# Four 32-column fp32 tiles side by side for the layers between attention and the conv gates

**Trace summary.** How to read it: one execution, slowest core, us unless ns; L and a number is a source line. 1 busy time by engine, 2 the same in 40 slices (tenths; PEclk the granted TensorE clock), 3 DMA queues, 4 the chain that set the end, 5 groups by cost and what they waited for, 6 DMA issues and landing times.

```text
span 449.9 us, 5599 instructions; the slowest of 8 cores (429.0 to 449.9 us)
## 1 busy us (share of the span) xinstructions
PE 423.9 (94%) x2119; PEld 292.4 (65%) x2119; DVE 266.8 (59%) x437; ACT 194.0 (43%) x196; POOL 245.1 (54%) x162
## 2 busy tenths in 40 slices
PE   5999999997998897999999999999889899999997
PEld 4999976995996666667666666766555463333332
DVE  1674224999958999244699888877895822100000
ACT  3673256126117171756686767766661020010100
POOL 2335156848637777452479999999965900000000
PEclk9799999999899896999999999999998868888888
DMA  7999945622223994499999999999999999988910
GB/s 164 297 283 358 331 176 194 217 87 95 93 95 102 328 350 154 164 310 313 307 306 312 318 337 295 315 330 336 342 335 304 334 343 347 347 299 251 331 74 23
DMA packets 21161, 115.87 MB, mean 258 GB/s; under 512 B 2288, under 2 KB 5200, under 8 KB 8976
## 3 DMA queue, kind: packets, MB, share of 16 engines
q1 hardware_dynamic: 20848, 115.13, 78.3%
q10 hardware_dynamic: 288, 0.39, 0.3%
HBM read 115.25 MB, written 0.26 MB: 257 GB/s over the span
## 4 chain that ended last, share of the span: by engine, by line
PE 74%; DVE 18%; POOL 2%; issue 2%; DMA 2%; ACT 1%; SPq 0%; DVEq 0%; ACTq 0%
PE ps L1125 18%; PE ps L841 17%; PE ps L843 15%; PE ps L842 15%; DVE w_lo L1293 6%; PE ps L857 3%; POOL taps_pool L611 2%; DMA ring<-w_all 2%; PE ps L959 1%; PE ps L963 1%; DVE kn L1308 1%; PE ps L972 1%; DVE st_y L1284 1%; ACT w_hi L640 1%; DVE st_m L1301 1%
## 5 line engine op out<-in xcount | busy, mean ns | idle before, releaser
L553 POOL TENSOR_TENSOR w_lo<-ring,w_hi 128x768 fp32r<-128x768 f32 (+1 forms) x43 | 113.6, 2657 | 56.8 <-ACT w_hi L640 56.3
L1293 DVE TENSOR_TENSOR w_lo<-ring,w_hi 128x1280 fp32r<-128x1280 f32 (+1 forms) x43 | 84.9, 1981 | 39.3 <-ACT w_hi L640 39.2
L841 PE MATMUL ps<-w_hi,xg 128*128 128x512 f32 (+1 forms) x204 | 85.9, 421 | 10.2 <-DVE w_lo L1293 6.8
L640 ACT ACTIVATE w_hi<-ring 128x2048 fp32r<-128x2048 f32 (+1 forms) x43 | 80.6, 1875 | 34.1 <-PE ps L843 33.0
L843 PE MATMUL ps<-w_lo,xg 128*128 128x512 f32 (+1 forms) x204 | 82.7, 406 | 0.0
L842 PE MATMUL ps<-w_hi,xg 128*128 128x512 f32 (+1 forms) x204 | 82.6, 405 | 0.0
L841 PEld LDWEIGHTS ps<-w_hi,xg 128*128 128x128 f32 (+1 forms) x204 | 52.9, 259 | 16.9 <-issue 12.4
L843 PEld LDWEIGHTS ps<-w_lo,xg 128*128 128x128 f32 (+1 forms) x204 | 52.8, 259 | 5.4
L842 PEld LDWEIGHTS ps<-w_hi,xg 128*128 128x128 f32 (+1 forms) x204 | 53.1, 260 | 4.8
L841 PE MATMUL ps<-w_hi,xT_hi 128*96 128x512 f32 (+1 forms) x120 | 47.6, 396 | 4.6 <-DVE w_lo L1293 2.1
L553 POOL TENSOR_TENSOR w_lo<-extra,w_hi 128x768 fp32r<-128x768 f32 x16 | 47.7, 3009 | 2.6 <-ACT w_hi L640 2.6
(11 more groups left out here) (205 smaller groups left out, 620.0 us busy)
## 6 DMA issues: line engine op xcount, KB each, us to landing
ring<-w_all SPq DMA_DIRECT2D x56, 1024.0 KB, 8.1
extra<-w_all SPq DMA_DIRECT2D x31, 1024.0 KB, 8.1
w_raw<-w_all SPq DMA_DIRECT2D x6, 1024.0 KB, 16.2
ring<-w_all SPq DMA_DIRECT2D x6, 768.0 KB, 13.0
xT<-xT_d SPq DMA_DIRECT2D x8, 256.0 KB, 8.8
ring<-w_all SPq DMA_DIRECT2D x8, 256.0 KB, 9.8
xg_raw<-w_all SPq DMA_DIRECT2D x2, 1024.0 KB, 9.7
extra<-w_all SPq DMA_DIRECT2D x2, 768.0 KB, 12.3
```

Of the source, the lines that this page charges most:

```text
L553: pool.tensor_tensor(cut(w_lo), z, cut(w_hi).bitcast(F32), ALU.subtract).then_inc(lo_pool, 1)
L640: act.activation(cut(w_hi), z, ACT.Copy).then_inc(hi_ready, 1)
L841: pe.matmul(o, x_hi, hi, start=first, stop=False)
L1293: v.tensor_tensor(cut(w_lo), z, cut(w_hi).bitcast(F32), ALU.subtract).then_inc(lo_dve, 1)
```

**Timings so far.**

| | before |
|---|---|
| time, median of 3 | 437.37 us |
| span of the profiled execution, slowest core (core 7) | 449.9 us |
| spans of cores 0 to 3 | 429.0 to 434.0 us |
| TensorE busy, core 7 | 423.9 us, 94% |
| VectorE, ScalarE, GpSimd busy | 266.8, 194.0, 245.1 us |
| transfers | 115.87 MB, mean 258 GB/s |
| chain that ended last, TensorE's share | 74% |

**Reference program.**

```
def reference(x, ...):
    for layer in range(2):
        h = rms_norm(x, norm_g)
        if layer == 0:   # gated MLP over chunks | dilated attention (3 groups, 8 heads of 64)
            x = x + mixer_ab(h, w_in, ...)      # concat of 1024, then @ w_out (1024 x 1024)
        else:            # conv module | short gated conv
            x = x + mixer_cd(h, w_in (1024 x 2560), ...)
        h = rms_norm(x, ffn_norm_g[layer])
        x = x + (silu(h @ w_gate) * (h @ w_up)) @ w_down      # 1024 -> 2816 -> 1024

def mixer_cd(h, w_in, ...):
    proj = h @ w_in
    c = proj[..., :512] * sigmoid(proj[..., 512:1024])        # lin, gate
    c = silu(layer_norm(causal_depthwise_conv(c, 31 taps) + b))
    gate_b, gate_c, hv = split(proj[..., 1024:], 3)           # gb, gc, hv
    d = gate_b * causal_depthwise_conv(gate_c * hv, 3 taps)
    return concat([c, d]) @ w_out
```

**Patch.** From the output projection of layer 0 to the last gate block of layer 1, the weights are no longer split; TensorE multiplies the raw chunks in fp32. The 96 tokens become 3 groups of 32. For one group and one block of 128 inputs, four matmuls with a 128x32 stationary operand stand side by side in the array, each over its own quarter of the weight columns and into its own 32 partitions. The residual, the hidden layer and the norms take that layout (partition = 32 x quarter + token). The mean square comes from a matmul with a 128x128 matrix. The w_hi and w_lo buffers become six chunk slots as soon as the last projections are through; there are 8 extra slots in place of 7.

```diff
-SPLIT_CHUNKS = C_CD + 6
+SPLIT_CHUNKS = C_OUT
-EXTRA = 7
+EXTRA = 8
+AFTER_HEAD = [C % RING for C in range(C_OUT - 1 - RING, C_OUT - 1)] + \
+    [RING + 2 * (C % SPLITS) + e for C in range(C_OUT - SPLITS, C_OUT) for e in range(2)] + \
+    [RING + 2 * SPLITS + i for i in (2, 3, 4, 0, 1, 5, 6, 7)]
...
@@ sync: what a transfer waits for @@
+                elif RING <= s < EXTRA_0:
+                    sp.wait_ge(*used(next(x for x in range(C_OUT - SPLITS, C_OUT) if x % SPLITS == (s - RING) // 2)))
...
@@ scalar @@
+            def silu(b):
+                ...
+                for r in range(GROUPS):
+                    ins = act.activation(group(sil[:, b % 2, :], r), group(ps[:, f0_bank(b, 0), :], r), ACT.Silu,
+                                         scale=rstd[:, R_F0 + r:R_F0 + r + 1])
...
@@ tensor @@
-                    ins = passes(ps[0:Q, banks[n], :], x_hi[:, k, :], x_lo[:, k, :], *parts(c, i, D, n * W, W), first, last)
+            def quads(bank, at, n, x, k, r, columns_of, first, last, spread=False):
+                for j in range(COLS):
+                    o = ps[G * j:G * (j + 1), bank, at:at + n]
+                    if spread:
+                        o = ps[G * j:G * (j + 1), bank, at:at + 4 * n].rearrange("q (e c) -> q e c", c=n)[:, j % 2]
+                    ins = pe.matmul(o, x[:, k, G * r:G * (r + 1)], columns_of(j), start=first, stop=last, skip_group_check=True)
+                return ins
+            def block(chunks, n, bank, groups=GROUPS, first_group=0):
+                per = KD // len(chunks)
+                for i, c in enumerate(chunks):
+                    pe.wait_ge(*raw_ready(c))
+                    for g in range(groups):
+                        for k in range(per * i, per * (i + 1)):
+                            ins = quads(bank, g * P, n // COLS, xT_g, k, first_group + g, block_columns(c, k % per, n),
+                                        k == 0 and g == 0, k == KD - 1, n < W)
+                    if i < len(chunks) - 1:
+                        ins.then_inc(chunk_done, 1)
+                return ins
...
-            for i in range(3):
-                block_rows([C_CD + 2 * i, C_CD + 2 * i + 1], W, i, 1, turn_c if i == 2 else None,
-                           TR_X2 if i == 0 else None).then_inc(cd_done, 1)
+            block_by_group([C_CD, C_CD + 1], 0, TR_X2, 1).then_inc(cd_done, 1)
+            mean_squares(1)
+            block([C_CD + 2, C_CD + 3], W, 1).then_inc(cd_done, 1)
+            block([C_CD + 4, C_CD + 5], W, 2).then_inc(cd_done, 1)
+            turn(TR_C, h[:, 0, 0:GROUPS * P], P, (c_ready, 1))
+            block([C_CD + 6, C_CD + 7], W, 3).then_inc(cd_done, 1)
+            block([C_CD + 8, C_CD + 9], W, 0, 2, 1).then_inc(cd_done, 1)
+            turn(TR_Y, h[:, 1, 0:GROUPS * P], P, (y_ready, 1))
```

More of the change, by code:

```diff
@@ L119 @@
 RING = 8
-EXTRA = 7
 SPLITS = 3
+EXTRA = 8
 WARM_UP = 21
 SPARE = {C_OUT - 1: 0, C_OUT: 1, C_OUT + 1: 2}
[L127 to L141, removed]
+C_LATE = C_OUT + 2
+AFTER_HEAD = [C % RING for C in range(C_OUT - 1 - RING, C_OUT - 1)] + \
+    [RING + 2 * (C % SPLITS) + e for C in range(C_OUT - SPLITS, C_OUT) for e in range(2)] + \
+    [RING + 2 * SPLITS + i for i in (2, 3, 4, 0, 1, 5, 6, 7)]
+EXTRA_0 = RING + 2 * SPLITS
+SPARE_0 = EXTRA_0 + EXTRA
+SLOTS = SPARE_0 + len(SPARE)
 def raw_slot(c):
     if c in SPARE:
[L147 to L154, removed]
+        return SPARE_0 + SPARE[c]
+    if c < C_LATE:
+        return c % RING
+    return AFTER_HEAD[(c - C_LATE) % len(AFTER_HEAD)]
 def slot_use(c):
@@ L206 @@
 S_Q = S_GV + 1
+G = 32
+GROUPS = Q // G
+COLS = 4
+R_F0, R_CD, R_F1 = 8, 11, 14
 def build(nc, w_all, xT_d, xres_d, vecs_d, mats_d, qkg_d, rope_d, rows_d, sguw_d, wmask_d, amask_d, out):
@@ L219, in build @@
         ident = alloc(ctx, "ident", [P, P])
-        xnat = alloc(ctx, "xnat", [P, D])
+        xres = alloc(ctx, "xres", [P, GROUPS, D // COLS])
+        mats = alloc(ctx, "mats", [P, 2, P])
+        avg, pair = mats[:, 0, :], mats[:, 1, :]
+        quad = alloc(ctx, "quad", [P, P])
         with ExitStack() as split:
@@ L279, in build @@
             extra = alloc(late, "extra", [P, EXTRA, CHUNK])
[L280 to L287, removed]
+            xT_g = alloc(late, "xT_g", [P, KD, Q])
@@ L288, in build @@
             sil = alloc(late, "sil", [P, 2, W])
             h = alloc(late, "h", [P, 2, W])
[L290 to L299, removed]
+            with ExitStack() as ffn0:
+                hT = alloc(ffn0, "hT", [P, NF, Q])
@@ L300, in build @@
             with ExitStack() as conv:
                 taps_dve = alloc(conv, "taps_dve", [P, OWN, C_TAPS])
[L302 to L306, removed]
+            with ExitStack() as ffn1:
+                x3T = alloc(ffn1, "x3T", [P, 4, 2, OWN])
+                h1T = alloc(ffn1, "h1T", [P, NF // 2, P])
@@ new lines, in build @@
+            alloc(late, "hT_place", [P, NF, Q])
+            taps_pool = alloc(late, "taps_pool", [P, 2, OWN // 2, C_TAPS])
+            cT = alloc(late, "cT", [P, 4, Q])
+            yT = alloc(late, "yT", [P, 4, Q])
+            c_acc = alloc(late, "c_acc", [P, 4, OWN])
+            c_sq = alloc(late, "c_sq", [P, 4, OWN])
+            d_acc = alloc(late, "d_acc", [P, 4, OWN])
+            d_tap = alloc(late, "d_tap", [P, 4, OWN])
+            ccat = alloc(late, "ccat", [P, KD, OWN])
+            x3 = alloc(late, "x3", [P, W])
@@ L358, in raw, with row_columns @@
                 return p_raw[:] if SPARE[c] == 0 else xg_raw[:, 2 - SPARE[c], :, 0:T - N0]
-            if c == ONCE:
-                return once_raw[:]
             if s < RING:
                 return ring[:, s, 0:n]
-            if s < RING + EXTRA:
-                return extra[:, s - RING, 0:n]
-            return w_raw[:, (c - LATE) % 2, freed_by(c) % SPLITS, 0:n]
+            if s < EXTRA_0:
+                return w_raw[:, (s - RING) % 2, (s - RING) // 2, 0:n]
+            return extra[:, s - EXTRA_0, 0:n]
         def columns(c, first, last):
[L369 to L378, removed]
+            return raw(c)[:, first:last], lambda w: w[:, c % SPLITS, first:last]
+        def row_columns(c, i, j):
+            z, n = raw(c), D // COLS
+            if len(z.shape) == 3:
+                return z[:, COLS * i + j, :]
+            return z[:, i * D + j * n:i * D + (j + 1) * n]
         def raw_ready(c):
@@ L480, in chunk @@
                     sp.wait_ge(*used(2 * BLOCKS.index(("k", 2)) + 1))
[L481 to L488, removed]
+                elif RING <= s < EXTRA_0:
+                    sp.wait_ge(*used(next(x for x in range(C_OUT - SPLITS, C_OUT) if x % SPLITS == (s - RING) // 2)))
+                elif s in (EXTRA_0 + 2, EXTRA_0 + 3):
+                    sp.wait_ge(*used(C_OUT))
+                elif s in (EXTRA_0, EXTRA_0 + 1):
+                    sp.wait_ge(*used(C_OUT + 1))
+                elif s in (EXTRA_0 + 4, EXTRA_0 + 5):
+                    sp.wait_ge(scores_done, HEADS // 2 * (s - EXTRA_0 - 3))
+                elif s >= EXTRA_0 and s < SPARE_0:
                     sp.wait_ge(pv_done, HEADS)
-                elif LATE <= c < LATE + 2 * SPLITS:
-                    sp.wait_ge(*used(freed_by(c)))
                 n = chunk_size(c)
@@ L544, in split_lo @@
                 n = chunk_size(c)
[L545 to L550, removed]
+                at = lo_columns(n)
                 z, cut = columns(c, at, n)
@@ L782, in _ @@
-            for c in range(C_D0, C_CD - 1):
-                split_hi(c + 3)
-                if c == C_D0 + 1:
-                    hidden_hi(len(F0_BLOCKS) - 1)
-            norm(1, C_CD + 2)
-            cd_c = {x: C_CD + 2 * i for i, x in enumerate(CD_BLOCKS)}
-            def ahead(name):
-                for c in (cd_c[name], cd_c[name] + 1):
-                    if c + 3 < SPLIT_CHUNKS:
-                        split_hi(c + 3)
-            ahead("lin")
-            split_hi(cd_c["gate"] + 3)
+                concat(TR_B + e, slots(turned_b(e)), as_slots(cat[:, 4 + 2 * e:6 + 2 * e, :]))
@@ new lines, in squares, with group @@
+            def squares(which):
+                for r in range(GROUPS):
+                    act.wait_ge(x_ready, GROUPS * which + r + 1)
+                    at = GROUPS * which + r
+                    act.activation(sil[:, r // 2, D // COLS * (r % 2):D // COLS * (r % 2 + 1)], xres[:, r, :], ACT.Square, accum_out=ssum[:, at:at + 1])\
+                        .then_inc(ss_ready, 1)
+            def group(ap, r):
+                return ap[:, r * P:(r + 1) * P]
+            def silu(b):
+                act.wait_ge(gate_done, b + 1)
+                act.wait_ge(norm_ready, 1)
+                if b >= 2:
+                    act.wait_ge(h_ready, b - 1)
+                for r in range(GROUPS):
+                    ins = act.activation(group(sil[:, b % 2, :], r), group(ps[:, f0_bank(b, 0), :], r), ACT.Silu,
+                                         scale=rstd[:, R_F0 + r:R_F0 + r + 1])
+                ins.then_inc(silu_done, 1)
```

(169 more changed lines are left out.)

323 lines of the change are left out of this document (91 added, 232 removed).

**Predicted.** The prediction took TensorE to set the pace where the change acts. It summed 7 - 3 + 3 + 1 = 8 us faster, giving 429.5 us, range 421 to 445, with chances 0.77 faster, 0.03 no change, 0.20 slower.

**Effect.** New time over old: 1.0966, so slower.

The kernel with the change takes 487.25 us (median of 6 runs, 477.96 to 488.12) against 437.38 us before. The ratio is 1.0966, 95% interval 1.0908 to 1.1024: about 42 us slower. The ratio leaves disturbed runs out, so it is smaller than that of the two medians.

What follows compares the result with a forecast made beforehand.

Steps and rivals of the forecast that it cites:

- central sum: Output projection to conv gates on TensorE: new quads 77 + 39 + 5 = 122 us against about 131, 9 us less.
- What a quad costs: New matmuls: four tiles stream as well as two, at 1.71 ns a column, so a quad of 128 takes 0.22 us.
- the attention scores' extra time: Attention scores: two quads of 128 take 0.57 us, of which 0.14 us is the switch to a full-width group, paid once.
- The strongest way to the other side: Each quad keeps a start-up cost, 0.285 us for 128 columns; stage grows about 22 us, kernel about 452; slower given 0.20.
- The convolution chain: Causal convolution's transpose to averaging matmuls, 16.8 us: TensorE's filler shrinks about 5 us, the chain becomes the path, costing 3 us.
- Waits for the low halves: Changed stages: waits for the low halves and at the norm give back about 3 us more.
- Earlier transfers: Last projections: transfers, at 0.68 of capacity, start sooner on the old split buffers, removing 1 us of waits at the end.

**Why the prediction was wrong.**

The prediction forecast 429.5 us, 8 us faster, and the kernel became about 42 us slower (ratio 1.0966, interval 1.0908 to 1.1024). The step that failed is its central sum, 122 us for the new matmuls against 131 for the old, which added the array's time alone and put the supply of TensorE's instructions at nothing. Measured in its place: 36.3 us of stops for instructions on core 5, and slower running behind them.

**The main cause.** A quad is four matmuls, each with 32 tokens as its stationary operand, side by side in the array. The quads multiply TensorE's instructions: a block of 128 inputs by 512 weight columns took three matmul records and now takes 24, each with a weight load. The instructions come in pieces of 16 KB, 256 of them, over the DMA engines that also bring the weights. Quads of 128 columns use a piece up in 3.7 us; with the weights flowing the pieces came only every 5.5 to 6 us, and TensorE stood still at the seams, where one piece ends and the next begins, 36.3 us in 20 stops on core 5. Each of these stops ended 0.8 to 1.5 us after a piece had landed. With the records of these blocks halved and the array's column cycles kept, the kernel took 450.1 us where the kernel before took 445.1 on the same chip (ratio 1.0125), and the gate and up blocks of the first feed-forward took 66 to 67 us on the eight cores, in place of 92 to 101. With every instruction kept and a quarter of the weight bytes moved, they took 66 to 69 us. With the records kept and the array's work in the five full gate and up blocks halved, that stretch still took 90 to 96 us.

The Trainium skill ("Runtime: NRT & Kernel Launch", Instruction fetch mechanics) says that the instruction memory is refilled in 16 KiB blocks of 256 instructions over a DMA queue of the sequencer's own, and that the cost of crossing a block is mostly hidden. The trace agrees with the first half (43 packets, 0.70 MB) and with the second for the kernel before (17 packets, 4.2 us of issue waits); in the changed kernel the crossing is not hidden.

**What a quad costs: mis-sized, by little.** The prediction worked out 0.22 us for a quad of 128 columns from pairs of wider tiles. In runs without a stop it is 0.229 to 0.230 us (24 quads in 5.49 us; 48 quads in 11.05 us), and a quad of 256 columns 0.4325 us, where 0.4375 was forecast. It was right to put the attention scores' extra time down to the switch of tile size and not to each quad. But 0.23 us times three is 0.69 us, and the three fp32r passes took 0.70: the gate and up blocks had next to nothing to gain. Almost without stops they take 66 to 69 us, against 67.7 before. Of the 9 us that the sum saved, 3.5 rested on a hundredth of a microsecond in each of the 352 quads of 128 columns.

**The strongest way to the other side: wrong in kind.** It gave quads a start-up cost of their own, 0.285 us each, and 452 us. The array showed none of it. The cost was in the supply of instructions, which the prediction did not count. The demand could be counted beforehand: 17 pieces of 16 KB in the profile before, and 3 us of array time per chunk for what would be 192 instructions. The pace at which pieces can come beside the weights could not be read there, as the kernel before seldom asked for one: 3 from 220 to 320 us.

**The low clock behind the stops.** After a stop TensorE runs at its lower level for a while: 33 records took 2.13 us after a stop of 2.8 us, where 27 took 1.04 at the full clock. The granted clock was 0.91 from 240 to 280 us and 0.50, the lower level alone, from 264.5 to 266.5, right behind that stop. So the stops cost more than their own length: on core 5 the gate and up blocks took 100.4 us with 24.9 us of stops, and the 75.5 us left are 6 to 10 more than the 66 to 69 of the kernels almost without stops.

**The convolution chain: right.** From the transpose that starts the causal convolution to the average the prediction took 16.8 us and expected TensorE to run out of other work. It took 16.9 us on core 5 with 3.4 us of waiting at the end (16.8 and 1.6 on core 3 before), and 16.9 with the records halved. After that wait the eight averaging matmuls took 1.97 us instead of 1.10, and the stretch from the average to the last feed-forward 15.4 us instead of 11.1, at a granted clock of 0.68. That this is a cost of the change is not shown: in the kernel before the stretch took 15.5 us on cores 4, 5 and 7 (clock 0.67 on core 5), and in the changed kernel 11.5 on core 6.

**Waits for the low halves: right.** The old kernel's waits for split weights and activations from 220 to 345 us, 4.0 us on core 3, shrank to 0.3.

**The 1.3% that stays with the records halved.** A stop of 2.0 us at the start of the down projection and a granted clock of 0.86 from 300 to 320 us on core 3 are part of it: the down projection took 35.9 to 38.9 us on the eight cores, against 35.0 to 35.1 before. The rest was not taken apart.

**Earlier transfers: right, and worth nothing.** The prediction let the transfers start sooner, on the old split buffers, and took off 1 us of waits at the end. The DMA share from 180 to 200 us rose from 0.68 to 1.00 and the two waits for weights at the end, 1.2 us, are gone. But TensorE, late by 40 us, then left the slots full.

**How the weights delay the instructions: half settled.** With a quarter of the weight bytes and all of the instructions, the pieces came every 3.9 us instead of 5.9 and the gate and up blocks took 66 to 69 us. So the delay comes from sharing with the weights. It lies ahead of a piece's own packet and not in it: the packet takes about 1 us in both (an estimate: 1.1% of 16 engines over 100 us for 17 pieces, and 1.7% over 66 us). Counted from each seam, taken as every 256th instruction of TensorE, the next piece's packet started after 2.4 us in the changed kernel and after 1.2 us with a quarter of the bytes (medians over the eight cores, in the gate and up blocks). The delay is not the length of one transfer: with chunks cut into four transfers of 256 KB that start came after 3.2 us and the stretch took 98 to 102 us. The Trainium skill ("DMA: Bandwidth & Descriptors", Queues, rings and completion order) says that a DMA engine takes turns between its queues and finishes a whole packet of descriptors before it switches. By that rule shorter packets would have let the pieces through sooner, if the wait were for the packet under way; with the profile's packets cut from 7.3 to 1.9 KB the measurement shows no such gain, and no run here shows the turns themselves, or that the profile's packets are those of the rule. What a piece waits for before its packet starts stays open.

**What to carry to other kernels.**

Count TensorE's instructions beside its column cycles: in this profile an fp32 matmul is two matmul records and two weight loads, and small tiles side by side multiply them without filling the array any longer. Here 256 instructions per 7 us of array time went through beside a full weight stream (the quads of 256 columns in the down projection, at 0.99 of the DMA engines' time on core 5, and the kernel with half the records, at 0.98), and 256 per 3.7 us did not. Where tiles can be wider for the same cycles, as two of 64 columns in place of eight of 32, the wider form gives the array the same work for a quarter of the instructions.

**What was not expected of the hardware.**

- TensorE stops of 0.2 to 4.5 us that no semaphore explains, at distances of 128 matmul records or twice that, each ending, on core 5, 0.8 to 1.5 us after 16 KB of instructions had landed. They come when 256 instructions last less than the arrival of the next 16 KB: one piece per 5.9 us with the weights on the engines for 75.5% of their time, per 3.9 us at 26.7%.
- No sign of instructions held far ahead: on core 5 the first stop for issue came 5 us into the gate and up blocks, and from there on the seams without a stop were never two in a row up to the down projection.
- Half the array work in the first feed-forward's gate and up blocks made the stops longer and the blocks hardly shorter: 49.0 us of issue waits against 36.3 on core 5, and 90 to 96 us for the blocks against 92 to 101.
- Transfers of 256 KB in place of 1 MB left the pieces' pace as it was, 5.6 against 5.9 us.
